# One product of 16 columns per old sample state, from a table of keys and receivers side by side, in place of two products of 8

## What was changed

A new table `key_recv` holds, for each pair of heads and each sample, the 8 key columns and behind them the 8 receiver columns. VectorE fills it with two copies of 256 elements a partition, in its own order between the work on the sample chunk's inverse and the tables `x_tables`. TensorE waits for it and makes one product of 16 columns for each state, all into bank 2. ScalarE reads its two halves out of bank 2 with a stride. The table takes the 512 elements a partition of `Rb`, once the last prompt chunk is solved and until the samples' `Rb` is written.

```diff
+        key_recv = view(ring0, NPAIR, NB * 2 * NS).rearrange("p a (b x) -> p a b x", b=NB)
...
+        kr_ready = sem("kr_ready")
...
             act.wait_ge(ro_ps, 1)
-            act.activation(ro_sb[:, 0], psum[:, 2, 0:256], ACT.Copy).then_inc(ro_out, 1)
-            act.activation(ro_sb[:, 1], psum[:, 3, 0:256], ACT.Copy).then_inc(ro_out, 1)
+            both = psum[:, 2, :].rearrange("p (q k s) -> p q k s", k=2, s=NS)
+            act.activation(ro_sb[:, 0].rearrange("p (q s) -> p q s", s=NS), both[:, :, 0, :], ACT.Copy).then_inc(ro_out, 1)
+            act.activation(ro_sb[:, 1].rearrange("p (q s) -> p q s", s=NS), both[:, :, 1, :], ACT.Copy).then_inc(ro_out, 1)
...
+            dve.wait_ge(u_ps, NTP)
+            for side, src in enumerate((KK, rho)):
+                ins = dve.tensor_copy(key_recv[:, :, :, NS * side:NS * side + NS], src[:, :, NP_:].rearrange("p a (b s) -> p a b s", b=NB))
+            ins.then_inc(kr_ready, 1)
             own = same[0:NSM, 3, 0:NSM:NS].unsqueeze(2).broadcast_to([NSM, NB, HD])
...
             pe.wait_ge(st_out, NPAIR)
+            pe.wait_ge(kr_ready, 1)
             for p in range(NPAIR):
                 for b in range(NB):
                     for e in range(2):
-                        sl, c0 = slice(64 * e, 64 * e + 64), NP_ + NS * b
+                        sl = slice(64 * e, 64 * e + 64)
                         st = rho[sl, p, 64 * b:64 * b + 64]
-                        for bank, src in ((2, KK), (3, rho)):
-                            ins = pe.matmul(psum[sl, bank, 64 * p + NS * b:64 * p + NS * b + NS], st, src[sl, p, c0:c0 + NS],
-                                            start=True, stop=True)
+                        ins = pe.matmul(psum[sl, 2, 128 * p + 16 * b:128 * p + 16 * b + 16], st, key_recv[sl, p, b, :], start=True, stop=True)
             ins.then_inc(ro_ps, 1)
```

## What the kernel has to compute

```python
def wkv_scan(S0, r, w, k, v, kk, a):
    def step(S, inp):
        r_t, w_t, k_t, v_t, kk_t, a_t = inp
        sa = jnp.einsum('bhij,bhj->bhi', S, -kk_t)
        S = S * w_t[:, :, None, :] + sa[..., None] * (kk_t * a_t)[:, :, None, :] + v_t[..., None] * k_t[:, :, None, :]
        return S, jnp.einsum('bhij,bhj->bhi', S, r_t)
    xs = tuple(jnp.moveaxis(t.astype(F32), 1, 0) for t in (r, w, k, v, kk, a))
    S, ys = lax.scan(step, S0.astype(F32), xs)
    return S, jnp.moveaxis(ys, 0, 1)
```

## The kernel as it stood

| what | value |
|---|---|
| median of 3 runs | 1913.41 us (1911.81 to 1917.85) |
| time of the profiled execution | 1905.03 us |
| span of the profile | 1903.3 us, 33085 instructions |
| busy, TensorE matmul (PE) | 1728.6 us (91%) |
| busy, TensorE weight load (PEld) | 1170.5 us (61%) |
| busy, VectorE (DVE) | 610.4 us (32%) |
| busy, ScalarE (ACT) | 409.4 us (22%) |
| busy, GpSimd (POOL) | 331.9 us (17%) |
| mean granted TensorE clock | 0.944 of full speed |
| chain that ended last, by engine | PE 68%, DMA 13%, DVE 8%, issue 4%, ACT 3% |

### Its profile

One profiled execution on the slowest core, in us unless ns is written; L12 is line 12 of the kernel. 1 busy time (PEld: TensorE's weight loads), 2 busy tenths in 40 slices (PEclk: granted clock), 3 DMA queues, 4 the chain that ended last, 5 costly groups with the idle time before them and its releaser, 6 DMA issues.

```text
span 1903.3 us, 33085 instructions
## 1 busy us (share of the span) xinstructions
PE 1728.6 (91%) x12237; PEld 1170.5 (61%) x12237; DVE 610.4 (32%) x1297; ACT 409.4 (22%) x962; POOL 331.9 (17%) x545
## 2 busy tenths in 40 slices
PE   6999988799987899997999998899999999999966
PEld 3777642588854555554777646566666666666632
DVE  2331026444335654441000147611111111111147
ACT  3010035122105434441000021111111111111121
POOL 4000000345201113331000000022222222222210
PEclk7999988899958999998999998999999999999988
DMA  9112136100104469989020322389999999999966
GB/s 324 61 44 100 45 145 232 38 3 3 23 3 132 155 212 339 337 296 335 1 88 1 101 77 72 123 332 395 383 390 378 376 386 391 391 381 387 378 244 241
DMA packets 127044, 396.97 MB, mean 209 GB/s; under 512 B 31320, under 2 KB 33370, under 8 KB 105302
## 3 DMA queue, kind: packets, MB, share of 16 engines
q1 hardware_dynamic: 101654, 333.00, 46.5%
q0 software_dynamic: 25280, 62.46, 9.2%
HBM read 381.64 MB, written 36.54 MB: 220 GB/s over the span
## 4 chain that ended last, share of the span: by engine, by line
PE 68%; DMA 13%; DVE 8%; issue 4%; ACT 3%; SPq 2%; POOL 0%; ACTq 0%; DVEq 0%; POOLq 0%
PE psum L2611 12%; PE psum L2446 10%; DMA arena<-in_w_exp_up 10%; PE psum L1970 9%; PE psum L2616 3%; PE psum L2335 3%; PE psum L2641 3%; PE psum L2456 3%; SPq L411 2%; PE psum L2389 2%; DMA arena<-in_w_ada 2%; PE psum L2351 2%; PE psum L2353 2%; PE psum L2647 2%; PE psum L2681 1%
## 5 line engine op out<-in xcount | busy, mean ns | idle before, releaser
L2611 PE MATMUL psum<-arena 128*128 128x256 f32 x1024 | 232.3, 384 | 8.0 <-DMA arena<-in_w_exp_up 6.9
L2611 PEld LDWEIGHTS psum<-arena 128*128 128x128 f32 x1024 | 192.8, 191 | 59.5 <-issue 31.0
L2446 PE MATMUL psum<-arena 128*128 128x288 f32 x768 | 188.7, 408 | 8.5 <-DMA arena<-in_w_in 8.5
L1970 PE MATMUL psum<-arena 128*128 128x292 f32 (+1 forms) x736 | 183.7, 411 | 2.0 <-DVE arena L1288 2.0
L2446 PEld LDWEIGHTS psum<-arena 128*128 128x128 f32 x768 | 146.4, 191 | 50.6 <-issue 8.7
L1970 PEld LDWEIGHTS psum<-arena 128*128 128x128 f32 (+1 forms) x736 | 137.0, 186 | 48.2 <-issue 7.2
L702 POOL TENSOR_TENSOR arena<-arena 64x256 f32<-64x256 f32 x102 | 75.1, 737 | 411.7 <-DVE arena L1403 373.0
L1818 DVE TENSOR_TENSOR arena<-arena,psum 128x256 f32<-128x256 f32 x64 | 22.8, 356 | 333.6 <-ACT arena L1153 333.6
L2616 PE MATMUL psum<-arena 128*64 128x256 f32 x1024 | 117.7, 379 | 1.6 <-ACT arena L1146 0.8
L2641 PE MATMUL psum<-arena 128*128 128x512 f32 x256 | 115.2, 592 | 0.0
L2616 PEld LDWEIGHTS psum<-arena 128*64 128x64 f32 x1024 | 84.0, 134 | 44.8 <-issue 22.8
(11 more groups left out here) (499 smaller groups left out, 2524.0 us busy)
## 6 DMA issues: line engine op xcount, KB each, us to landing
arena<-in_w_exp_gate SPq DMA_DIRECT2D x64, 1024.0 KB, 9.1
arena<-in_w_exp_up SPq DMA_DIRECT2D x64, 1024.0 KB, 14.2
arena<-in_w_exp_down SPq DMA_DIRECT2D x64, 1024.0 KB, 11.8
arena<-in_cache_v POOLq DMA_DIRECT2D x128, 256.0 KB, 5.4
arena<-in_cache_k SPq DMA_DIRECT2D x128, 256.0 KB, 5.4
arena<-in_w_ada SPq DMA_DIRECT2D x12, 2048.0 KB, 10.6
arena<-in_w_in SPq DMA_DIRECT2D x10, 2048.0 KB, 11.1
arena<-ykD SPq DMA_DIRECT2D x3, 3072.0 KB, 17.3
```

The lines of the kernel that those rows point to most:

```text
L1970: ins = pe.matmul(psum[0:M, banks[k], 0:NCOL // 2], w[:, c, :], hT[:, c, NCOL // 2 * k:NCOL // 2 * (k + 1)], start=(c == 0), stop=(c == DC ...
L2446: ins = pe.matmul(psum[:, b0 + half, 0:NT // 2], w[:, a, col], src[:, a, NT // 2 * half:NT // 2 * (half + 1)], start=(a == 0), stop=(a == ...
L2611: ins = pe.matmul(psum[:, 2, EFF * k:EFF * k + EFF], hgT[0][:, c, :], wgu[0][:, k, c, :], start=(c == 0), stop=(c == DC - 1))
```

## A guess before measuring

TensorE alone was taken to set the time at the products; 128 fewer loads and products save 6.0 to 7.0 us, about 6.5, cut to 6 for the clock. From 1913.4 us this gives 1907.4 us, range 1903.5 to 1911.5.

## On the chip

The changed kernel took 1899.64 us (median of 4 executions, 1899.11 to 1900.80), the kernel before 1912.61 us in the same comparison (4 executions, 1910.36 to 1917.85): 13.0 us less. The profiled executions lie closer together: 1905.03 us and 1899.11 us, with spans of 1903.3 and 1897.3 us, 6.0 us apart.

What follows compares the result with a forecast made beforehand.

Steps and rivals of the forecast that it cites:

- the forecast's mechanism: Old states' products on TensorE: the change removes 128 loads and products, so 6.0 to 7.0 us leave the path.
- The load sets the price of a product: Old states' products on TensorE: the 64x64 state's load is the price, 54 ns at half clock, also with 16 columns.
- a straight line towards wider products: Old states' products: between 54 ns and 111 ns for 64 columns, a product of 16 columns would cost 62 ns.
- It counted 256 products: Old states' products: 256 run back to back for 13.85 us, 54 ns each with its load; 128 are removed.
- The two VectorE copies cost nothing: VectorE ends its tables almost 4 us before the products, then idles 21.40 us, so two added copies cost nothing.
- The stride of the evictions may cost 0.1 us: ScalarE's evictions after the products keep number and size; their stride may add 0.1 us.
- The clock keeps part of the gain, so 6.0 us instead of 6.5: After the products: full clock back at the same moment leaves 3.5 us, with the same work all; 6 us taken.
- The way to slower: 580 to 600 us: thinner activity brings the clock back later, up to 14 us more, about 1921 us; slower 0.06.
- The level that the gain is taken from, and the width of the range: Whole kernel: 6.0 us subtracted from 1913.4 us gives 1907.4 us, range 1903.5 to 1911.5 us.

## Afterwards

### Why the gain came by the forecast's mechanism and the time did not come out

The forecast was 1907.4 us, 6.0 us under the kernel before, in a range from 1903.5 to 1911.5 us. The first comparison gave 1899.64 us against 1912.61 us, 13.0 us less. The direction came out, time and range did not.

**The main cause of the gain is the pairs of weight load and matmul that went away.** Every product on a 64x64 float32 state stands in the trace as two pairs of load and matmul. With 256 such pairs the stretch of the old states' products takes 13.85 us, 54 ns a pair; with 128 it takes 7.01 us, 55 ns a pair. When each product of 16 columns was made twice, with the table, its wait and the strided evictions out of one bank left in, it took 13.86 us again and the kernel was back at 0.9988 (0.9969 to 1.0007) of the kernel before; with two products of 8 columns out of the same table it took 13.85 us and the kernel stood at 1.0001 (0.9980 to 1.0022). The load and the matmul of a pair went and came back together in all of these runs, so they show the price of a pair; that the load is the half of it that sets the price is argued, not shown.

**By the traces the gain is 6.6 us.** From the first product to the start of the output normalisation, four traces with 256 pairs (two of the kernel before, one of each kernel that has the pairs back) took 47.1, 47.8, 47.8 and 47.9 us, mean 47.65; three of the changed kernel took 41.1, 41.0 and 41.0 us, mean 41.03. Behind that point the four took 1326.1, 1329.9, 1331.1 and 1324.0 us, mean 1327.8; the three took 1327.1, 1326.5 and 1330.1 us, mean 1327.9. So the gain of the stretch passes on, and none is seen to be added later; but behind the stretch the traces lie up to 7 us apart, so 1 or 2 us more could hide there.

Point by point:

- *The load sets the price of a product.* Its number came out. The forecast gave 54 ns by the load alone, or 62 ns by a straight line towards wider products; a pair cost 54 ns with 8 columns and 55 ns with 16, and the line was of no use. Its far end, 111 ns for a pair of 64 columns, is not a price of columns alone. It was taken from the solve, whose results all go to partitions 0 to 63, while those of the old states go to partitions 0 to 63 and 64 to 127 in turn. Further on in the first trace of the kernel before, the sample outputs' products have the solve's shapes and the same half clock, but their results go to the two halves in turn: their 32 pairs (the groups of 4 from 551.09 to 553.12 us) take 63 ns each, the solve's 16 pairs 123 ns each:

```profile
548.45 1.97 PE L2225 MATMUL psum<-arena 64*64 64x64 f32 x16 [0.78 <-DVE arena L1474]
...
551.09 0.48 PE L2231 MATMUL psum<-arena 64*64 64x64 f32 x4 [0.68 <-ACT arena L981]
...
552.64 0.48 PE L2232 MATMUL psum<-arena 64*64 64x64 f32 x4
```

  That the loads fill the stretch doesn't single them out either: in the solve they cover 1.78 of 1.97 us too, at 111 ns for a load of the same size. The Trainium skill, "TensorE: Matmul & The Clock Gate", section "LDWEIGHTS (loading the stationary operand)", puts a load at its number of columns divided by 1.2, in ns; an estimate from it for 64 columns is 53 ns. By that figure, the trace agrees at half clock, with 13.75 us over 256 loads, 54 ns each.
- *It counted 256 products.* A misreading of the rows: there are 128 products and two pairs of instructions for each. The sum was made by rows and did not suffer.
- *The two VectorE copies cost nothing.* Right: they took 0.50 us and were over 5.9 us before the products started, in the trace with each product made twice 4.0 us.
- *The stride of the evictions may cost 0.1 us.* It cost nothing: 0.39 and 0.38 us, as before.
- *The clock keeps part of the gain, so 6.0 us instead of 6.5.* Not so. The products run at half clock in both kernels, and the full clock comes back near the same piece of work and not at the same moment. In ten-microsecond stretches of the first trace of the kernel before, of its second trace, then of the changed kernel's first:

```profile
570.00:580.00 10.00, 9.12 (x47) 5.48 (x46) 2.48 (x5) 5.83 (x10) 0.00 (x0) 0.89 0.18 44
...
560.00:570.00 10.00, 9.17 (x24) 2.03 (x22) 8.06 (x13) 0.00 (x0) 0.00 (x0) 0.50 0.00 0
570.00:580.00 10.00, 9.83 (x42) 4.76 (x39) 2.31 (x4) 4.11 (x8) 0.00 (x0) 0.58 0.11 29
...
550.00:560.00 10.00, 9.17 (x22) 1.98 (x20) 8.99 (x14) 0.00 (x0) 0.00 (x0) 0.50 0.00 0
560.00:570.00 10.00, 9.38 (x42) 4.76 (x38) 1.39 (x3) 5.03 (x9) 0.00 (x0) 0.61 0.12 31
```

  The two lines of the second trace and the two of the changed kernel show nearly the same work at nearly the same clock, ten microseconds apart: the changed kernel reached its products 4.2 us earlier in this trace, and was through with them in 6.8 us less. The first trace of the kernel before is the odd one. By its 0.89 the full clock was back at about 572.2 us, 5.0 us ahead of the normalisation, against 578.4 us and 2.7 us in the second and 567.8 us and 2.4 us in the changed kernel; that is why its stretch took 47.1 us and not 47.8. So the return moves by some 2 us against the work from one execution to the next, and against this trace alone the changed kernel did lose 0.8 of its 6.8 us. Over all traces the deduction made the gain too small, 6.0 us against 6.6. The way to slower, a full clock that comes back later, did not come about; its price of 14 us also took 7.18 us of matmul for each 10 us, where the kernel before has 5.08 us from 590 to 600 us.
- *The level that the gain is taken from, and the width of the range.* This is the step that failed. The forecast subtracted 6.0 from 1913.4 us, the median of three executions, though the profiled execution of the same kernel had taken 1905.03 us, and gave the result 4 us to either side. On another occasion 31 executions of the kernel before had a median of 1908.29 us, from 1900.16 us at a mean granted clock of 0.950 to 1916.85 us at 0.942. The traces show the same: the products are reached at 526.4 us with a clock of 0.94 ahead of them, and at 534.0 us with 0.91, in two kernels that do not differ up to there. Four executions beside four can't place a gain of 6.6 us in such a scatter. With the level of the larger sample and the gain of the traces the sum would have been 1908.3 - 6.6 = 1901.7 us: the level was 5.1 us too high, the gain 0.6 us too small, and 2 of the 7.8 us between forecast and measurement are left.

Against larger samples the changed kernel stood at 0.9953 (0.9933 to 0.9974) and 0.9954 (0.9933 to 0.9974), 8.1 and 8.6 us less in the medians, with medians of its own of 1900.19 and 1899.88 us. It was the kernel before that came out 4 us lower than in the first comparison.

**What stays open.** The medians give 8.1 and 8.6 us where the traces give 6.6 us; the intervals reach from 5.0 to 12.8 us and hold it. Taken together, the 57 executions of the kernel before and the 22 of the changed kernel in the two later comparisons have means 8.6 us apart, with a 95% interval of 6.5 to 10.7 us: 6.6 us lies at its very edge, so chance may be all of the 2 us between, but more of a gain than the stretch shows is as well possible. Outside the stretch the time at half clock came to 146 to 187 us in the four traces with 256 pairs and to 144 to 168 us in the three of the changed kernel, too scattered to tell. With only 8 wide products instead of 64, the time fell by a further 8.0 us in the median while the stretch up to the normalisation fell by 5.5 us, again more than the traces place; the part behind, 1325.1 us, was not shorter than in the others. A slight effect of a shorter stretch on later clock drops is not ruled out. Why the first four executions of the kernel before all lay at 1910.36 us or above, where 8 of 31 did later, was not tried; chance alone would do this about once in 200 times.

### What to carry to other kernels

Where many small products each bring their own stationary matrix, count the loads: a second product on the same weights brought its loads again, and putting its columns beside the first's was free (here 8 against 16 columns, 13.85 against 13.86 us for 256 pairs, at half clock and in products whose results go to the two halves of the partitions in turn; nothing between 16 and 128 columns and nothing at full clock was tried). A helper that gathers the columns must end before the weights are ready; here it had 4 to 6 us to spare. And before a range is set, compare the profiled execution with the timed ones: if they lie 8 us apart, a gain of 6 us can show as anything from next to none to double, as two profiled spans of 1898.3 and 1897.3 us and the first comparison's 13.0 us did here.

### What the runs showed of the hardware that was not expected

- Each float32 product of a 64x64 state appears as two pairs of load and matmul, 54 ns a pair at half clock, both for 8 and for 16 columns. With 128 columns and 16 pairs the stretch took 1.97 us, 123 ns a pair with its start and end counted. That is as long as the solve's 16 pairs of 64 columns, whose results all go to partitions 0 to 63; products of 64 columns whose results go to the two halves in turn took 63 ns a pair. That the turn is the cause was not tried by itself.
- The clock is at half from about the sample states' transposes on and stays there for the products, 0.53 to 0.56 over the 35.5 to 47.9 us up to the normalisation, although TensorE is busy for 84 to 88% of them. In the first trace of the kernel before TensorE had waited 3.3 us for the loads of the states ahead of the transposes; in the second it had waited 1.6 us and the clock fell to half all the same, during the transposes (0.91 from 529 to 531 us, 0.50 from there); and in the kernel with each product made twice the clock was at 0.50 from 525 to 529 us already, ahead of such a wait, with TensorE busy for 4.71 of the 5 us before. The Trainium skill, "TensorE: Matmul & The Clock Gate", section "HAM oscillation — how this bites in real kernels", describes a wait for a DMA that sends the next work into half clock. By that section the first trace agrees and the third does not; whether a shorter wait would keep the clock up was not tried.
- The granted clock ahead of the change differs between executions of the same program and goes with the time: the changed kernel reached its products at 527.5, 529.1 and 533.8 us with 0.93, 0.94 and 0.92 up to there, and the two kernels with 256 pairs out of the table, alike up to there, at 526.4 us with 0.94 and at 534.0 us with 0.91.
